# Expert products as four 32-column tiles, table fills spread over the heads, router tables moved

### Which function is being tuned?

```python
def clamped_swiglu(hh):
    gate, up = jnp.split(hh, 2, axis=-1)
    gate = jnp.minimum(gate, SWIGLU_LIMIT)
    up = jnp.clip(up, -SWIGLU_LIMIT, SWIGLU_LIMIT)
    return gate * jax.nn.sigmoid(SWIGLU_ALPHA * gate) * (up + 1.0)

def moe_ffn(h, w_router, b_router, w1, b1, w2, b2):
    logits = (h @ w_router + b_router).astype(jnp.float32)
    top_logit, top_e = lax.top_k(logits, TOP_K)
    top_w = jax.nn.softmax(top_logit, axis=-1)
...
    xs = h[row_tok].reshape(n_blocks, MOE_BLOCK, d)

    def expert_block(args):
        xb, e = args
        hid = clamped_swiglu(xb @ w1[e] + b1[e])
        return hid @ w2[e] + b2[e]

    ys = lax.map(expert_block, (xs, block_e)).reshape(rows, d)
    out = jax.ops.segment_sum(ys.astype(jnp.float32) * row_w[:, None], row_tok, num_segments=n)
```

### What does the change do?

Every block kind now runs as units of 32 tokens, each as four 32-column tiles side by side, each tile on its own quarter of the output columns. Bias selectors, copies and stores follow that layout (four stores of 1 KB rows for a block where there were two). The table fills are issued three at a time at heads 1 to 7. The router tables `hot_n`, `hot_e` and `r_mask` to `r_val` move to other memory; two of the first four w2 loads wait for nothing new, the other two for `logits_ok`.

```diff
-PIECES = {BIG: 4, MID: 3, LOW: 2}
+LANE = 32
+LANES = P // LANE
...
-        hot_n = at("hot_n", [P, NT * TOPK, 3, MAXB], BF16, arena)
-        hot_e = at("hot_e", [E, 1 + TOPK, MAXB], BF16, arena + 12 * 1024)
+        hot_n = at("hot_n", [P, NT * TOPK, 3, MAXB], BF16, Z.pos)
+        hot_e = at("hot_e", [E, 1 + TOPK, MAXB], BF16, Z.pos + 7 * D)
...
-        R = Region(arena + 24 * 1024)
+        R = Region(Z.pos + 8 * D)
...
-        ring += [ring_b[:, i, :] for i in (1, 4)] + [ring_d[:, i, :] for i in range(4)]
+        ring += [ring_b[:, i, :] for i in (1, 4)] + [ring_d[:, i, :] for i in (2, 3, 0, 1)]
...
-            sp_.wait_ge(arena_free, 1)
             for c_ in range(W2C):
+                if c_ == 2:
+                    sp_.wait_ge(logits_ok, 1)
                 load(w2_slot(c_), w_e2[0, 0, c_ * 2 * P:(c_ + 1) * 2 * P, :].rearrange("(k p) n -> p k n", p=P), 2)
...
-            def fill_rows():
-
-
-                for r0 in range(S * TOPK, MAXROWS, S // 2):
+            def fill_rows(n):
+
+                for r0 in range(S * TOPK + 3 * n * (S // 2), min(S * TOPK + 3 * (n + 1) * (S // 2), MAXROWS), S // 2):
                     pool.dma_start(ys_d[r0:r0 + S // 2, :], x[0, 0:S // 2, :]).then_inc(ys_filled, 16)
...
-                if h == 1:
-                    fill_rows()
+                if h >= 1:
+                    fill_rows(h - 1)
...
-                if kind == BIG:
-                    act.dma_start(rows(0, DH), y_out[0:DH, :]).then_inc(y_stored, 16)
-                    act.dma_start(rows(DH, DH), y_out[DH:P, :]).then_inc(y_stored, 16)
...
+                rows = ys_d[row:row + kind, :] if isinstance(row, int) else ys_d[bass.ds(row, kind), :]
+                for g in range(LANES):
+                    act.dma_start(rows[:, g * 256:(g + 1) * 256].rearrange("(u t) n -> t u n", t=LANE),
+                                  y_out[LANE * g:LANE * g + LANE, 0:w].rearrange("p (u n) -> p u n", u=kind // LANE)
                                   ).then_inc(y_stored, 16)
...
-                    if kind == BIG:
-                        for u in range(4):
-                            mm(ps[:, u, :], xT_e[:, c_, :], w[:, :, u * 256:(u + 1) * 256], start=False, stop=last,
-                               skip_group_check=True).then_inc(used[u], 1)
-                        continue
-                    for u in range(2):
-                        for s_ in range(2):
-                            cols = slice(s_ * 512 + u * 256, s_ * 512 + (u + 1) * 256)
-                            ins = mm(ps[DH * s_:DH * s_ + DH, u, :], xT_e[:, c_, 0:DH], w[:, :, cols], start=False,
-                                     stop=last, skip_group_check=True)
...
+                    for u in range(kind // LANE):
+                        for g in range(LANES):
+                            ins = mm(ps[LANE * g:LANE * g + LANE, u, :], xT_e[:, c_, LANE * u:LANE * u + LANE],
+                                     w[:, :, g * 256:(g + 1) * 256], start=False, stop=last, skip_group_check=True)
+                            if u == kind // LANE - 1:
+                                ins.then_inc(used[g], 1)
...
+                        for u in range(kind // LANE):
+                            for g in range(LANES):
+                                ins = mm(ps[LANE * g:LANE * g + LANE, 4 + u // 2, u % 2 * 256:u % 2 * 256 + 256],
+                                         h_k[:, 2 * u + k % 2, LANE * (k // 2):LANE * (k // 2) + LANE],
                                          w[:, half, g * 256:(g + 1) * 256], start=False, stop=last,
                                          skip_group_check=True)
```

More of the change, by code:

```diff
@@ L283, in trunk_layer @@
         r_val = R("r_val", [P, TOPK, NT * E])
-        assert R.pos <= c0 and 12 * 1024 + 10 * MAXB <= 24 * 1024
+        assert R.pos <= F.pos - 24 * D and 2 * NT * TOPK * 3 * MAXB <= 7 * D
         top = limit - 2 * CW * 4
@@ L304, in trunk_layer @@
         brow1 = M("brow1", [8, 2 * D // 4], F32R)
-        brow2 = M("brow2", [8, D // 2], F32R)
+        brow2 = M("brow2", [8, D // 4], F32R)
         assert M.pos <= F.pos - 8 * D
-        sel1 = at("sel1", [8, 7 * P], F32R, F.pos - 4 * D)
+        sel = at("sel", [8, P], F32R, F.pos - 4 * D)
         assert M.pos <= F.pos
@@ L318, in trunk_layer @@
         tok_id = K("tok_id", [P, 1])
-        sel_i = at("sel_i", [4, 11 * P], F32, F.pos)
-        sel_t = at("sel_t", [4, 3 * P], F32, F.pos + 11 * P * 4)
-        sel2 = K("sel2", [8, 4 * P], F32R)
+        sel_i = at("sel_i", [4, P], F32, F.pos)
         tri = K("tri", [P, P], BF16)
@@ L454, in trunk_layer @@
         cols_ok = sem("cols_ok")
-        arena_free = sem("arena_free")
         sel_in = sem("sel_in")
@@ L669, in _ @@
                       allow_small_or_imprecise_dtypes=True).then_inc(consts, 1)
[L670 to L680, removed]
+            pool.iota(sel_i[:, :], pattern=[[1, LANES], [0, LANE]], base=0, channel_multiplier=0,
                       allow_small_or_imprecise_dtypes=True).then_inc(consts, 1)
@@ L686, in _ @@
                                pattern=[[1, P]], channel_multiplier=-1).then_inc(consts, 1)
[L687 to L690, removed]
+            pool.wait_ge(consts, 13)
             pool.tensor_scalar(sel_i[:, :], sel_i[:, :], tok_id[0:4, 0:1], None, ALU.is_equal).then_inc(consts, 1)
-            pool.wait_ge(consts, 20)
-            pool.tensor_tensor(sel_i[:, 7 * P:10 * P], sel_i[:, 7 * P:10 * P], sel_t[:, :], ALU.add).then_inc(consts, 1)
             pool.wait_ge(x_again, 16 * NT)
@@ L707, in _ @@
             pool.wait_ge(h2_turned, NT)
-            pool.wait_ge(consts, 21)
+            pool.wait_ge(consts, 14)
             for part in range(2):
[L710 to L716, removed]
+                pool.dma_start(sel[4 * part:4 * part + 4, :].bitcast(F32), sel_i[:, :]).then_inc(sel_in, 16)
+            pool.wait_ge(sel_in, 32)
             pool.dma_start(gate_end[:, :], row_ap(mod_d, 5 * D, D)).then_inc(end_in, 16)
@@ L721, in _ @@
             pool.wait_ge(slots_ok, 1)
-            pool.wait_ge(consts, 22)
             pool.wait_ge(bias_stored, 64)
@@ L740, in load_b2 @@
             def load_b2(e):
-                for j in range(2):
-                    row = bias2_d[:, bass.ds(e, 1), :].rearrange("r o (a j n) -> r (o a) j n", a=2, j=2)
-                    pool.dma_start(brow2[4 * j:4 * j + 4, j * 256:(j + 1) * 256].bitcast(F32), row[:, :, j, :]
+                for part in range(2):
+                    pool.dma_start(brow2[4 * part:4 * part + 4, :].bitcast(F32),
+                                   bias2_d[part, bass.ds(e, 1), :].rearrange("o (g n) -> (o g) n", g=4)
                                    ).then_inc(b2_in, 16)
@@ L778, in _ @@
                 feed(b, LOW)
-            pool.wait_ge(y_stored, nb * 32)
+            pool.wait_ge(y_stored, nb * 64)
             pool.sem_inc(passed, 1)
@@ L990, in copy_hidden @@
                 act.wait_ge(hid_turned, b + 1)
-                w = 2 * P * PIECES[kind]
+                w = 2 * P * kind // LANE
                 src = ps[:, 6:8, :].rearrange("p b n -> p (b n)")[:, 0:w]
@@ L995, in sigmoid @@
             def sigmoid(b, kind):
-                w = D // 4 * PIECES[kind]
+                w = D // 4 * kind // LANE
                 act.wait_ge(gate_ok, b + 1)
@@ L1005, in rows_out @@
                 if not isinstance(b, int) or b >= 1:
-                    act.wait_ge(y_stored, b * 32)
+                    act.wait_ge(y_stored, b * 64)
                 src = ps[:, 4:6, :].rearrange("p b n -> p (b n)")[:, 0:w]
@@ L1009, in rows_out @@
                 act.wait_ge(y_ok, b + 1)
-                def rows(first, n):
-                    return ys_d[row + first:row + first + n, :] if isinstance(row, int) else ys_d[bass.ds(row + first, n), :]
-                if kind == BIG:
-                    act.dma_start(rows(0, DH), y_out[0:DH, :]).then_inc(y_stored, 16)
-                    act.dma_start(rows(DH, DH), y_out[DH:P, :]).then_inc(y_stored, 16)
-                elif kind == MID:
-                    act.dma_start(rows(0, DH).rearrange("t (s n) -> s t n", s=2), y_out[:, 0:512]).then_inc(y_stored, 16)
-                    act.dma_start(rows(DH, P // 4).rearrange("t (g n) -> g t n", g=4), y_out[:, 512:768]
+                rows = ys_d[row:row + kind, :] if isinstance(row, int) else ys_d[bass.ds(row, kind), :]
+                for g in range(LANES):
+                    act.dma_start(rows[:, g * 256:(g + 1) * 256].rearrange("(u t) n -> t u n", t=LANE),
+                                  y_out[LANE * g:LANE * g + LANE, 0:w].rearrange("p (u n) -> p u n", u=kind // LANE)
                                   ).then_inc(y_stored, 16)
-                else:
-                    act.dma_start(rows(0, DH)[:, 0:512], y_out[0:DH, 0:512]).then_inc(y_stored, 16)
-                    act.dma_start(rows(0, DH)[:, 512:D], y_out[DH:P, 0:512]).then_inc(y_stored, 16)
             act.wait_ge(ys_filled, 16 * ((MAXROWS - S * TOPK) // (S // 2)))
@@ L1316, in _ @@
```

(42 more changed lines are left out.)

### What does the profiler show before the change?

The page is one execution under the profiler, slowest core; times in us unless marked ns, Lnnn a source line. Parts: engine busy times, 40 slices in busy tenths (PEclk is TensorE's granted clock), DMA queues, the critical chain, the costliest instruction groups (busy, mean ns, idle before and its releaser), DMA issues.

```text
span 1753.4 us, 20882 instructions
## 1 busy us (share of the span) xinstructions
PE 1548.9 (88%) x7479; PEld 708.6 (40%) x7479; DVE 405.6 (23%) x571; ACT 335.2 (19%) x420; POOL 204.7 (12%) x318
## 2 busy tenths in 40 slices
PE   3999967999994899999999999999999988778760
PEld 3888644668873222222222223344444322222210
DVE  6843123334457100001100001011011101001007
ACT  4322444763231100001001001010010000000002
POOL 2000200000151100000101000010011111101105
PEclk8999788999996799999999999999999999999995
DMA  9865391103373779999999999999999999999976
GB/s 352 318 236 182 117 325 62 61 6 96 120 287 137 274 259 347 350 346 348 330 347 351 336 346 369 361 396 386 406 377 389 410 398 405 397 409 405 399 302 237
DMA packets 115657, 525.16 MB, mean 300 GB/s; under 512 B 17511, under 2 KB 19223, under 8 KB 79471
## 3 DMA queue, kind: packets, MB, share of 16 engines
q1 hardware_dynamic: 94640, 459.32, 68.5%
q0 software_dynamic: 14480, 54.11, 9.1%
q10 hardware_dynamic: 6496, 11.17, 1.7%
HBM read 508.35 MB, written 36.06 MB: 310 GB/s over the span
## 4 chain that ended last, share of the span: by engine, by line
PE 73%; DMA 15%; DVE 5%; issue 3%; SPq 3%; ACT 2%; POOL 0%; ACTq 0%; DVEq 0%; POOLq 0%
PE ps L1851 17%; PE ps L1887 9%; PE ps L1845 6%; PE ps L1857 6%; DMA ring_d<-in_w_e 6%; PE ps L1561 6%; PE ps L1562 6%; PE ps L1563 6%; PE ps L1893 3%; PE ps L1883 3%; DMA ring_b<-in_w_e 3%; DMA ring_c<-in_w_e 3%; SPq L523 2%; PE ps L1907 1%; PE ps L1701 1%
## 5 line engine op out<-in xcount | busy, mean ns | idle before, releaser
L1502 DVE TENSOR_SCALAR gate_c<-ps 128x512 f32<-128x512 f32 (+2 forms) x32 | 27.7, 866 | 994.6 <-PE ps L1857 442.1
L1887 PE MATMUL ps<-ring_d,hidT 128*64 128x512 f32 x896 | 224.7, 613 | 10.6 <-DMA ring_d<-in_w_e 10.6
L1851 PE MATMUL ps<-raw,xT_e 128*64 128x512 f32 x864 | 207.8, 611 | 24.7 <-DMA raw<-in_w_e 24.6
L987 ACT COPY xT_e<-ps 128x512 f32<-128x512 f32 (+2 forms) x33 | 24.0, 728 | 677.5 <-PE ps L1907 677.5
L1851 PE MATMUL ps<-ring_b,xT_e 128*64 128x512 f32 x480 | 116.1, 610 | 8.9 <-DMA ring_b<-in_w_e 8.9
L1851 PEld LDWEIGHTS ps<-raw,xT_e 128*64 128x64 f32 x864 | 55.0, 138 | 162.0 <-issue 113.5
L1851 PE MATMUL ps<-ring_c,xT_e 128*64 128x512 f32 x448 | 106.6, 602 | 8.9 <-DMA ring_c<-in_w_e 8.9
L743 POOL DMA_DIRECT2D brow<-bias_parts x64 | 35.8, 560 | 665.0 <-PE ps L1866 364.4
L1561 PE MATMUL ps<-hT_hi,w_hi 128*128 128x512 f32 x256 | 103.3, 404 | 3.1 <-DVE hT_lo L1186 3.1
L1562 PE MATMUL ps<-hT_lo,w_hi 128*128 128x512 f32 x256 | 102.1, 399 | 0.0
L1563 PE MATMUL ps<-hT_hi,w_lo 128*128 128x512 f32 x256 | 101.7, 397 | 0.0
(11 more groups left out here) (350 smaller groups left out, 1918.5 us busy)
## 6 DMA issues: line engine op xcount, KB each, us to landing
ring_d<-in_w_e SPq DMA_DIRECT2D x128, 1024.0 KB, 12.5
raw<-in_w_e SPq DMA_DIRECT2D x124, 1024.0 KB, 11.8
ring_b<-in_w_e SPq DMA_DIRECT2D x68, 1024.0 KB, 8.2
ring_c<-in_w_e SPq DMA_DIRECT2D x64, 1024.0 KB, 12.3
raw<-in_w_ada SPq DMA_DIRECT2D x24, 1024.0 KB, 7.9
raw<-in_w_in SPq DMA_DIRECT2D x12, 1024.0 KB, 6.7
raw<-in_w_gate SPq DMA_DIRECT2D x8, 1024.0 KB, 5.0
expert_rows<-y_out ACTq DMA_DIRECT2D x43, 128.0 KB
```

The source lines that it names most:

```text
L1851: ins = mm(ps[DH * s_:DH * s_ + DH, u, :], xT_e[:, c_, 0:DH], w[:, :, cols], start=False, stop=last, skip_group_check=True)
L1887: ins = mm(ps[DH * q:DH * q + DH, 4, :], h_k[:, k % 4, DH * (k // 4):DH * (k // 4) + DH], w[:, half, q * 512:(q + 1) * 512], start=False, ...
```

### How fast was the old version?

| what | value |
| --- | --- |
| median of three runs | 1755.3 us (1754.06 to 1761.09) |
| the profiled execution | 1755.09 us, span 1753.4 us |
| PE busy | 1548.9 us, 88% of the span |
| chain that ended last | PE 73%, DMA 15%, DVE 5%, issue 3% |
| 230 to 290 us (heads 1 and 2) | PE busy 30.43 of 60 us, clock 0.74, DMA share 0.67 |
| 760 to 1079 us (MID blocks) | PE busy all of it, clock 1.00, DMA share 0.93, 346 GB/s |
| 1079 to 1407 us (BIG and LOW by turns) | PE busy all of it, clock 1.00, DMA share 1.00, 389 GB/s |
| 1407 to 1700 us (LOW blocks) | PE busy 237.69 of 293 us, DMA share 1.01, 399 GB/s |

### Did it help?

The kernel now needs 4.7% less time.

The kernel after takes 1674.66 us (median of four runs, 1673.04 to 1676.2), the kernel before 1757.99 us in the same comparison: a ratio of 0.9527, 95% interval 0.95 to 0.9554. The profiled execution of the kernel after took 1673.04 us, span 1671.4 us.

A forecast was written before the change was run, and what follows sets the result against it. TensorE was taken to set the pace in the MID and BIG/LOW stages, the weight DMA in the last LOW blocks. Sum: 1755 - 50 (tiles) - 31 (fills) - 1 (tables) + 2 (end) = 1675 us, range 1650 to 1705.

The forecast's parts named there:

- Width of tiles: MID blocks: no more width changes, 0.27 us a chunk or step; 38.9 to 34.6 us a block, 56 us over 13.
- BIG and LOW blocks unchanged: BIG and LOW blocks: columns times passes stay the same, so nothing changes there.
- The strongest rival: 32-column tiles cost 1.00 and 0.57 us a unit at any time: about 1804 us; slower was given 0.06.
- The DMA in MID blocks: MID stage: DMA must carry about 390 GB/s, as the next stage shows; 6 us taken off for it and 1 KB stores.
- Fills: Heads: head 2's bias no longer queues behind 19 fills; three fills fit in a head's idle time; 31 us won.
- Tables: First blocks: w2 loads start earlier, but no TensorE wait on them shows; 1 us won.
- The end: Very end of the kernel: four store issues instead of two cost 2 us.

### Why was the prediction right, and where luck helped it?

The measured 1674.66 us lies on the predicted 1675, in the range 1650 to 1705. The main cause is the MID blocks (96 rows): their stage is 54.9 us shorter, since TensorE no longer changes the width of its tiles twice in every chunk. The second is the table fills: 30.65 us less before the last w_out product.

The number is closer than its parts. The prediction took 80 us off a kernel before of 1755 us; measured, that kernel took 1757.99 us beside the kernel after, and the gain was 83.3 us (82.0 between the two profiled executions). About 3 us of the agreement are luck.

**Width of tiles.** The prediction read an excess of 0.27 us a chunk or step in the mixed MID blocks against unmixed LOW ones, called it the cost of changing width, and put a MID block at 34.6 us. The block takes 34.50. With only the order of widths alternated in the old kernel, which halves the changes, the block went from 38.9 to 36.90 us, so it is the change and not the 32-column tile that cost 0.13 us. What TensorE does in that time no row shows, but for the late weight loads.

**BIG and LOW blocks unchanged.** The prediction had nothing there. A pair of a BIG (128 rows) and a LOW (64 rows) block takes 1130.34 - 1061.35 = 68.99 us, where it took 68.72; a LOW w1 product 13.87 against 13.88. Right within 0.3 us a pair. The strongest rival, 32-column tiles that cost 1.00 and 0.57 us a unit at any time, is refuted by these products.

**The DMA in MID blocks, the step that missed.** The prediction said that the DMA must carry about 390 GB/s there and that the next stage, with BIG and LOW blocks by turns, shows that it can; it took 6 us off the tiles' 56 for the DMA and for the 1 KB stores. It carried 389 GB/s, TensorE waited for no weights, and nothing was lost: the stage won 54.9 us, not 50. But the reason given was not a sound one, for the next stage had other stores. The old kernel wrote each MID block with two stores, whose slowest dimensions had 2 and 4 steps. With the widths alternated and these stores kept, the MID blocks alone promise 28 us and the kernel won 9: the DMA moved 356 GB/s, the lead of the weights was used up when the MID blocks ended, and TensorE then waited. With the same widths and bytes but stores of 64 and 32 partitions, the same stretch moved 366 GB/s and the kernel took 1732.5 in place of 1746.1 us; from 640 to 1000 us a weight load landed a median 5.9 to 6.9 us after its issue, by its slot, in place of 16.0 to 18.4. In the new kernel, with its MID stores alone cut by quarters of the columns (slowest dimension 4), a weight load landed a median 17 to 18 us after its issue in place of about 6, and the kernel took 1682.7 us. So the four stores for a block, which the prediction booked as a cost, are part of the gain. The kernel before was near that limit: TensorE was busy all the time, at a DMA share of 0.93, but ScalarE already waited for the store of a MID block twice right after that stage, 18.22 and 13.36 us:

```profile
1114.05 0.80 ACT L1008 COPY y_out<-ps 128x768 f32<-128x768 f32 x1 [18.22 <-DMA expert_rows<-y_out]
...
1152.72 0.59 ACT L1008 COPY y_out<-ps 128x512 f32<-128x512 f32 x1 [13.36 <-DMA expert_rows<-y_out]
```

The landing times and the two store experiments show that the form of the MID stores holds the weights up. Why it does is not shown, as no row here shows the single DMA engines.

**Fills.** The prediction had 31 us, since the bias load of head 3 was issued 50.97 us after that of head 2, and the next 20.05 us later. Measured: 30.65 us less at the end of the last w_out product; the fills spread alone in the old kernel took it from 1755.2 to 1725.2 us, and all fills put back in the new one cost 27.5 us. Right.

**Tables.** The prediction had 1 us won by the earlier w2 loads. They cost 2.3 us: the last store of the h2 rows shared the DMA with them, took 7.50 us and held the copy of the logits, which by the program waits for it. With the loads late again the stretch from the last w_out product to that copy was 32.16 us, as before, against 34.48. The sign was wrong, since the loads were looked at only for who waits on them and not for whom they hold up.

**The end.** Two more store issues, twice, were put at 2 us. The stretch from the last copy of rows but one to the first gather of the results went from 16.76 to 18.96 us, but only about 0.9 us of it is theirs: with the fills alone spread, so with two stores a block, it took 16.77 us; with four stores and the fills put back, 17.66, and with four stores and the w2 loads late, 17.68, all with a w2 product of 8.8 us in it. The rest came with a granted clock of 0.77 where it had been 0.90, with 9.85 us for that product; with the widths alternated and the old stores the product took 9.85 us too, at a granted clock of 0.76 (1680 to 1698 us). So this term was near its size partly by luck.

The misses, 5 us too little for the tiles and 3 too much for the tables, have opposite signs, which, with the 3 us of the starting time, is why the result is closer than its terms.

### What carries over to other kernels?

Compare the same work in a mixed and an unmixed block before anything else: the difference in time per unit is the price of the mixing, and it says what a uniform layout brings (here 0.27 us a chunk or step, so 34.6 us a block where 34.50 were measured). Before a faster stage is counted as won, ask whether the DMA carries the new rate with the transfers of that very stage; a neighbour with other stores proves nothing: the BIG and LOW stage moved 389 GB/s, the alternated MID blocks with the old stores 356. A DMA that falls behind can show late: with the widths alternated TensorE first used up its lead of weights, without a wait in the w1 products of 13 MID blocks, and waited from 1063 us on, in the next stage. When a load is moved forward, look at who else needs the DMA at its new place: here the early w2 loads cost 2.3 us. Try small stores with their rows, and not a few pieces of the columns, as the slowest dimension: for the 0.39 MB of a MID block that was worth 13.6 us with the widths alternated and 8.1 us in the new kernel.

### What did the runs show of the hardware?

- A change between 64-column and 32-column tiles cost about 0.13 us of TensorE in float32 at a granted clock of 1.00 (a MID block took 36.90 us in place of 38.92 with 16 changes fewer); 32-column tiles four at a time, without changes, ran as fast as 64-column ones: 0.864 us a unit of 512 columns against 0.867.
- The MID stores are 0.39 MB in a block of 13.4 MB, 3% of the traffic. In the new kernel, cut into three stores by column quarters, they lowered what the DMA moved in that stage from 389 to 381 GB/s and raised the median landing of a 1 MB weight load from about 6 to 17 to 18 us. With alternated widths the old two stores gave 356 GB/s where stores by partition rows gave 366; the latter landed in 3.2 to 6.0 us, while the former held ScalarE up to 13.2 us.
- A 256 KB load behind 19 fills of 1 MB in one software queue landed 48.6 us after its issue. After three such fills it landed in 2.8 to 3.0 us: they had landed within 12.0 us of their issue, and it was issued 13.8 to 16.5 us after the issue of the last of them.
